# Attention weights turned by 32x32 blocks on VectorE and a round trip through DRAM, for four of eight head pairs

### What is the reference?

```python
def stick_breaking_attention(q, k, v):
    scale = HEAD_DIM ** -0.5
    for blk in range(S // SB_Q_BLOCK):
        ...
        z = jnp.einsum('bhqd,bhkd->bhqk', qb, kb).astype(jnp.float32) * scale
        past = jnp.arange(q1)[None, :] < jnp.arange(q0, q1)[:, None]
        log_1mb = jnp.where(past, jax.nn.log_sigmoid(-z), 0.0)
        rev_cs = lax.cumsum(log_1mb, axis=log_1mb.ndim - 1, reverse=True)
        log_w = jax.nn.log_sigmoid(z) + rev_cs - log_1mb
        w = jnp.where(past, jnp.exp(log_w), 0.0)
        outs.append(jnp.einsum('bhqk,bhkd->bhqd', w.astype(v.dtype), vb))
    return jnp.concatenate(outs, axis=2)

def hybrid_layer(x, w_in, w_out, ln_g, ln_b, rel_table, mixer_id):
    proj = jnp.einsum('bsd,de->bse', x, w_in)
    q, k, v, g = jnp.split(proj, 4, axis=-1)
    q, k, v = split_heads(q), split_heads(k), split_heads(v)
    o = stick_breaking_attention(q, k, v)
    o = o.transpose(0, 2, 1, 3).reshape(B, S, MIX_WIDTH)
    y = jnp.einsum('bse,ed->bsd', o * jax.nn.silu(g), w_out)
    return layer_norm(DEEPNORM_ALPHA * x + y, ln_g, ln_b)
```

### What was edited?

For pairs 0, 1, 4 and 5 TensorE no longer turns the weights. VectorE, after its multiplication, turns each 32x32 block of a chunk in place in the grid of blocks (from `take` into `keep`), one DMA (`send`) stores the chunk to DRAM, and four DMAs (`fetch`), one for each 32 partitions of the target, read the blocks back in exchanged order, in runs of 32 floats, into `take`. ScalarE and VectorE then split the turned chunk from `take` instead of from PSUM. The steps `send` and `fetch` stand in the list between the scores and the values of their pair; SyncE, which issued only the ring of weight loads, now walks the list, and issues a load at the step that frees its buffer. Two splits of queries' and gates' weights of pair group 1 (`qg_splits(1, 0, 1)`) move to an earlier place. Pairs 2, 3, 6 and 7 are turned by TensorE as before.

```diff
--- before.py
+++ after.py
@@ -90,6 +90,12 @@
 SILUS = 3
 
 
+BLOCK = 32
+BLOCKS = P // BLOCK
+BY_BLOCKS = (0, 1, 4, 5)
+BY_PE = tuple(p for p in range(PAIRS) if p not in BY_BLOCKS)
+
+
 OUT_ORDER = tuple(range(PAIRS))
 
 STORES = (slice(0, HALF), slice(HALF, 3 * DM // 4), slice(3 * DM // 4, DM))
@@ -109,6 +115,15 @@
 
     def turn(p, *chunks):
         return [(step, p, i) for i in chunks for step in ("turn_w", "turn_read")]
+
+    def read(p, *chunks):
+        return [("turn_read", p, i) for i in chunks]
+
+    def send(p, *chunks):
+        return [("send", p, i) for i in chunks]
+
+    def fetch(p, *chunks):
+        return [("fetch", p, i) for i in chunks]
 
     def v_tile(g, kt):
         return [("v", g, (kt, piece)) for piece in range(V_PIECES)]
@@ -121,15 +136,17 @@
              *qg_splits(0, 0, 1), *split(2, K_)]
 
     steps += [("v_both", 0, 0), ("v_read", 0, 0), ("v_read", 0, 1), ("qg", 0, 0), ("qg", 0, 1), *qg_splits(0, 2, 3),
-              *tile(0, 2), ("qg", 0, 2), ("qg", 0, 3), v_tile(0, 3)[0], ("turn_qg", 0, 0), ("q_read", 0, 0), *v_tile(0, 3)[1:],
-              ("v_read", 0, 3), ("z", 0, 0), ("z", 0, 1), ("turn_qg", 1, 0), *v_tile(0, 4),
-              ("k_read", 1, 0), ("v_read", 0, 4), ("z", 0, 2), ("k_read", 1, 1), ("q_read", 1, 0), *tile(0, 5),
-              *turn(0, 0, 1), ("z", 1, 0), *qg_splits(1, 0, 1), ("z", 1, 1), *v_tile(0, 6), *turn(0, 2), ("v_read", 0, 6),
-              ("z", 1, 2), ("qg", 1, 0), ("qg", 1, 1), *v_tile(0, 7), *qg_splits(1, 2, 3), ("v_read", 0, 7), ("split_w", 1, (V_, 0))]
+              *tile(0, 2), ("qg", 0, 2), ("qg", 0, 3), v_tile(0, 3)[0], ("turn_qg", 0, 0), ("q_read", 0, 0), *qg_splits(1, 0, 1),
+              *v_tile(0, 3)[1:], ("v_read", 0, 3), ("z", 0, 0), ("z", 0, 1), *send(0, 0, 1), *fetch(0, 0, 1), ("turn_qg", 1, 0),
+              *v_tile(0, 4), ("k_read", 1, 0), ("v_read", 0, 4), ("z", 0, 2), *send(0, 2), *fetch(0, 2), ("k_read", 1, 1),
+              ("q_read", 1, 0), *v_tile(0, 5), *read(0, 0), ("v_read", 0, 5), ("z", 1, 0), *read(0, 1), ("z", 1, 1),
+              *v_tile(0, 6), ("v_read", 0, 6), *read(0, 2), ("z", 1, 2), *send(1, 0, 1), *fetch(1, 0, 1),
+              ("qg", 1, 0), ("qg", 1, 1), *v_tile(0, 7), *qg_splits(1, 2, 3), *send(1, 2), *fetch(1, 2), ("v_read", 0, 7),
+              ("split_w", 1, (V_, 0))]
 
     steps += [("k", 2, (0, 0)), ("qg", 1, 2), ("qg", 1, 3), ("split_w", 1, (V_, 1)), *values(0), ("gate", 0, 0), *qg_splits(2, 0),
-              ("k", 2, (0, 1)), ("k_read", 2, 0), *turn(1, 0), ("turn_qg", 2, 0), ("q_read", 2, 0), ("k", 2, (1, 0)),
-              *turn(1, 1, 2), *qg_splits(2, 1), k_split(3, 0), ("k", 2, (1, 1)), k_split(3, 1), ("k_read", 2, 1), *values(1),
+              ("k", 2, (0, 1)), ("k_read", 2, 0), *read(1, 0), ("turn_qg", 2, 0), ("q_read", 2, 0), ("k", 2, (1, 0)),
+              *read(1, 1, 2), *qg_splits(2, 1), k_split(3, 0), ("k", 2, (1, 1)), k_split(3, 1), ("k_read", 2, 1), *values(1),
               ("gate", 1, 0), ("z", 2, 0)]
 
     steps += [("z", 2, 1), ("k", 3, (0, 0)), ("z", 2, 2), ("k", 3, (0, 1)), ("k_read", 3, 0),
@@ -141,15 +158,17 @@
               ("k", 4, (0, 1)), ("k_read", 4, 0), *turn(3, 0), ("turn_qg", 4, 0), ("q_read", 4, 0), ("k", 4, (1, 0)),
               *turn(3, 1, 2), ("split_w", 1, (V_, 3)), ("k", 4, (1, 1)), ("k_read", 4, 1), *values(3), ("gate", 3, 0), ("z", 4, 0)]
 
-    steps += [*v_tile(1, 0), ("z", 4, 1), ("z", 4, 2), ("v_read", 1, 0), *split(5, K_), *qg_splits(3, 0, 1), *tile(1, 1), *tile(1, 2),
-              *turn(4, 0, 1), *tile(1, 3), *turn(4, 2), ("turn_qg", 5, 0), ("q_read", 5, 0), ("k", 5, (0, 0)),
+    steps += [*v_tile(1, 0), ("z", 4, 1), ("z", 4, 2), *send(4, 0), *fetch(4, 0), *send(4, 1),
+              *fetch(4, 1), *send(4, 2), ("v_read", 1, 0), *split(5, K_), *qg_splits(3, 0, 1), *fetch(4, 2), *tile(1, 1), *tile(1, 2),
+              *read(4, 0, 1), *tile(1, 3), *read(4, 2), ("turn_qg", 5, 0), ("q_read", 5, 0), ("k", 5, (0, 0)),
               ("k", 5, (0, 1)), ("k_read", 5, 0), ("k", 5, (1, 0)), ("k", 5, (1, 1)), ("k_read", 5, 1), *split(6, K_),
               ("qg", 3, 0), ("qg", 3, 1), *qg_splits(3, 2, 3), *tile(1, 4), ("z", 5, 0), ("z", 5, 1), *tile(1, 5),
-              ("z", 5, 2), ("qg", 3, 2), ("qg", 3, 3), *v_tile(1, 6), ("res", 0, 0), ("split_wo", 0, 0), ("v_read", 1, 6),
+              ("z", 5, 2), *send(5, 0, 1), *fetch(5, 0, 1), *send(5, 2), *fetch(5, 2), ("qg", 3, 2), ("qg", 3, 3),
+              *v_tile(1, 6), ("res", 0, 0), ("split_wo", 0, 0), ("v_read", 1, 6),
               ("turn_qg", 6, 0), ("q_read", 6, 0), *v_tile(1, 7), ("split_wo", 1, 0), ("v_read", 1, 7)]
 
     steps += [("k", 6, (0, 0)), ("split_wo", 2, 0), *values(4), ("gate", 4, 0), ("split_wo", 3, 0), ("k", 6, (0, 1)),
-              ("k_read", 6, 0), *turn(5, 0), ("k", 6, (1, 0)), *turn(5, 1, 2), k_split(7, 0), ("split_wo", 4, 0),
+              ("k_read", 6, 0), *read(5, 0), ("k", 6, (1, 0)), *read(5, 1, 2), k_split(7, 0), ("split_wo", 4, 0),
               ("k", 6, (1, 1)), k_split(7, 1),
               ("k_read", 6, 1), *values(5), ("gate", 5, 0), ("z", 6, 0)]
 
@@ -213,6 +232,7 @@
             return ctx.enter_context(nc.semaphore(name))
 
         ps = ctx.enter_context(nc.psum_tensor("ps", [P, 8, HALF], F32))
+        blocks = nc.dram_tensor("blocks", (CHUNKS * len(BY_BLOCKS), P, HALF), F32, kind="Internal").ap()
 
         x_hi = sb("x_hi", [P, KT, SEQ], F32R)
         x_lo = sb("x_lo", [P, KT, SEQ], F32R)
@@ -301,6 +321,9 @@
         scanned = sem("scanned")
         carried = sem("carried")
         w_ready = sem("w_ready")
+        blocked = sem("blocked")
+        sent = [sem(f"sent{i}") for i in range(CHUNKS)]
+        fetched = [sem(f"fetched{i}") for i in range(CHUNKS)]
         turned = sem("turned")
         turned_hi_done = sem("turned_hi_done")
         turned_split = sem("turned_split")
@@ -402,8 +425,21 @@
             tile, slot = ((wt0, 0), (wt1, 0), (wt1, 2))[i]
             return tile[:, :, slot, :], tile[:, :, slot + 1, :]
 
+        def pe_turn(p, i):
+
+            return CHUNKS * BY_PE.index(p) + i
+
         def turn_bank(p, i):
-            return TB[(CHUNKS * p + i) % 2]
+            return TB[pe_turn(p, i) % 2]
+
+        def block_turn(p, i):
+
+            return CHUNKS * BY_BLOCKS.index(p) + i
+
+        def turn_source(p, i):
+
+            src = take[:, i, :] if p in BY_BLOCKS else ps[:, turn_bank(p, i), :]
+            return src.rearrange("p (t q) -> p t q", t=QH)
 
         def value_tiles(j):
 
@@ -484,7 +520,7 @@
                 load_w(0, QG_, u)
             sp.dma_start(ident[:, :], identity).then_inc(consts_loaded, 16)
             sp.dma_start(first[:, :], first_key).then_inc(consts_loaded, 16)
-            for at in range(RAWS, len(RING)):
+            def load_ring(at):
                 part, n, u = RING[at]
                 if RING_BEFORE[at] is not None:
 
@@ -497,6 +533,36 @@
                         sp.dma_start(raw[:, 0:HALF], x_own[:, HALF:DM]).then_inc(raw_sem(part, n, u), 16)
                 else:
                     load_w(n, part, u)
+
+            def send(p, i):
+                m = block_turn(p, i)
+
+                sp.wait_ge(blocked, m + 1)
+                sp.dma_start(blocks[m], keep[:, i, 1:]).then_inc(sent[i], 16)
+
+            def fetch(p, i):
+                m = block_turn(p, i)
+
+                sp.wait_ge(sent[i], 16 * (BY_BLOCKS.index(p) + 1))
+                source = blocks[m].rearrange("(a j) (t b q) -> b j t a q", a=BLOCKS, b=BLOCKS, q=BLOCK)
+                for b in range(BLOCKS):
+                    rows = take[b * BLOCK:(b + 1) * BLOCK, i, :].rearrange("j (t a q) -> j t a q", t=QH, q=BLOCK)
+                    sp.dma_start(rows, source[b]).then_inc(fetched[i], 16)
+
+            for at in range(RAWS, len(RING)):
+                if RING_BEFORE[at] is None or RING[RING_BEFORE[at]] == (K_, 0, 0):
+                    load_ring(at)
+            for step, p, i in STEPS:
+                if step == "send":
+                    send(p, i)
+                elif step == "fetch":
+                    fetch(p, i)
+                elif step in ("split_w", "split_wo", "res"):
+                    part, u = {"split_wo": (WO_, 0), "res": (RES_, 0)}.get(step) or i
+                    if (part, p, u) in RING_AT and (part != K_ or u == 1):
+                        for at in range(RAWS, len(RING)):
+                            if RING_BEFORE[at] == RING_AT[part, p, u]:
+                                load_ring(at)
 
             sp.wait_ge(k_done, 2 * PAIRS)
             sp.wait_ge(v_done, KT * GROUPS)
@@ -658,15 +724,16 @@
 
             def turn(p, i):
 
-                n = CHUNKS * p + i
-
-                pe.wait_ge(w_ready, n + 1)
-                if n >= 2:
-
-                    pe.wait_ge(turned_split, n - 1)
+                m = pe_turn(p, i)
+
+                pe.wait_ge(w_ready, CHUNKS * p + i + 1)
+                if m >= 2:
+
+                    before, chunk = divmod(m - 2, CHUNKS)
```

(26 more changed lines are left out.)

### Where does the old version spend its time?

How to read it: one execution, slowest core, us unless ns; L and a number is a source line. 1 busy time by engine, 2 the same in 40 slices (tenths; PEclk the granted TensorE clock), 3 DMA queues, 4 the chain that set the end, 5 groups by cost and what they waited for, 6 DMA issues and landing times.

```text
span 266.2 us, 3384 instructions; the slowest of 8 cores (264.8 to 266.2 us)
## 1 busy us (share of the span) xinstructions
PE 257.2 (97%) x1246; PEld 214.3 (81%) x1246; DVE 172.2 (65%) x261; ACT 135.7 (51%) x254; POOL 29.0 (11%) x38
## 2 busy tenths in 40 slices
PE   8999999999999999999999999999999999999990
PEld 8777888888888888888888878888888888888870
DVE  0337496318799357987977495216473556999775
ACT  2555586134776267756846272306335446587430
POOL 0450000000000021410600400000000040600200
PEclk9999999999999999999999999999999999999997
DMA  4998995500006853500632107000703231506202
GB/s 64 286 327 219 315 315 166 175 0 1 1 2 158 118 169 109 158 0 2 191 89 62 56 0 217 23 0 21 176 0 81 79 89 68 161 6 172 98 2 79
DMA packets 9087, 28.32 MB, mean 106 GB/s; under 512 B 1008, under 2 KB 1904, under 8 KB 9072
## 3 DMA queue, kind: packets, MB, share of 16 engines
q1 hardware_dynamic: 9072, 28.12, 37.9%
HBM read 27.59 MB, written 0.52 MB: 106 GB/s over the span
## 4 chain that ended last, share of the span: by engine, by line
PE 91%; DMA 4%; DVE 2%; SPq 1%; ACT 0%; issue 0%; DVEq 0%
PE ps L519 31%; PE ps L578 29%; PE ps L615 8%; PE ps L696 5%; PE ps L655 5%; PE ps L595 4%; PE ps L671 4%; PE ps L711 4%; DMA x_raw<-in_xT 4%; SPq L457 1%; PE ps L629 1%; DVE y L1071 1%; DVE x_lo L926 0%; DVE y L1099 0%; ACT x_hi L752 0%; SPq L473 0%
## 5 line engine op out<-in xcount | busy, mean ns | idle before, releaser
L519 PE MATMUL ps<-x_hi,w_hi 128*128 128x512 f32 x112 | 43.8, 401 | 0.4 <-ACT x_hi L752 0.4
L578 PE MATMUL ps<-w_hi,x_hi 128*128 128x512 f32 x112 | 44.1, 394 | 0.0
L578 PE MATMUL ps<-w_hi,x_lo 128*128 128x512 f32 x112 | 43.7, 390 | 0.0
L578 PE MATMUL ps<-w_lo,x_hi 128*128 128x512 f32 x112 | 43.6, 389 | 0.0
L519 PE MATMUL ps<-x_lo,w_hi 128*128 128x512 f32 x112 | 42.7, 392 | 0.1
L519 PE MATMUL ps<-x_hi,w_lo 128*128 128x512 f32 x112 | 42.6, 391 | 0.0
L977 DVE TENSOR_TENSOR_SCAN keep<-keep,first 128x512 f32<-128x512 f32 (+1 forms) x24 | 30.3, 1261 | 5.3 <-ACT take L841 5.2
L752 ACT ACTIVATE w_hi<-w_raw 128x1024 fp32r<-128x1024 f32 (+2 forms) x30 | 26.3, 891 | 9.6 <-DMA w_raw<-in_w_k 4.3
L752 ACT ACTIVATE vv<-ps 128x512 fp32r<-128x512 f32 x16 | 9.6, 600 | 39.4 <-PE ps L578 39.1
L434 POOL TENSOR_TENSOR o_whole<-osum 128x128 f32<-128x128 f32 x7 | 6.1, 878 | 207.8 <-DVE osum L1006 207.8
L992 DVE TENSOR_TENSOR vv<-ps,vv 128x512 fp32r<-128x512 f32 x16 | 11.0, 690 | 25.2 <-ACT vv L752 25.1
(11 more groups left out here) (108 smaller groups left out, 427.7 us busy)
## 6 DMA issues: line engine op xcount, KB each, us to landing
w_raw<-in_w_qg SPq DMA_DIRECT2D x9, 512.0 KB, 4.8
x_raw<-in_xT SPq DMA_DIRECT2D x7, 512.0 KB, 8.2
w_raw<-in_w_out SPq DMA_DIRECT2D x7, 512.0 KB, 3.7
third_raw<-in_w_qg SPq DMA_DIRECT2D x5, 512.0 KB, 5.8
w_raw<-in_w_v SPq DMA_DIRECT2D x4, 512.0 KB, 6.9
w_raw<-in_w_k SPq DMA_DIRECT2D x4, 512.0 KB, 3.6
v_raw<-in_w_v SPq DMA_DIRECT2D x3, 512.0 KB, 12.6
qg_raw<-in_w_qg SPq DMA_DIRECT2D x2, 512.0 KB, 14.5
```

What stands on the lines that cost most here:

```text
L519: mm = nc.tensor.matmul(ps[:, bank, :], w, x, start=(k == 0 and product == 0), stop=last)
L578: mm = nc.tensor.matmul(ps[:, PROJ[kt % 2], :], x, w, start=(k == 0 and product == 0), stop=(k == KT - 1 and product == 2))
```

### How fast was the old version?

| what | us |
|---|---|
| median of 3 runs | 270.19 |
| the runs | 270.19, 302.7, 268.48 |
| profiled execution, device time | 268.21 |
| its span on the slowest core | 266.2 |
| spans of the eight cores | 264.8 to 266.2 |
| PE busy | 257.2 (97%) |
| DVE busy | 172.2 (65%) |
| ACT busy | 135.7 (51%) |
| packets of the DMA queue, share of 16 engines | 37.9% |

### What did the forecast say?

The prediction took TensorE to set the time, with 91% of the span's last-ending chain on it. From about 269.3 us, less 5.3 of transposes, plus 1.7 of stalls, it gave 265.7 us, range 263 to 273.

### Faster or slower?

New time over old: 1.0253, so slower.

The changed kernel takes 275.85 us (median of 4 runs, 274.95 to 276.69) against 269.34 us for the kernel before (median of 4). The ratio is 1.0253, with a 95% interval of 1.0182 to 1.0324: slower by 2.5%.

The account below looks back on a forecast made before the run.

Parts of the forecast that it names:

- 5.3 us less TensorE work: On TensorE's path: 12 chunks, 48 transposes, taken out at 0.44 us per chunk; 5.3 us, the ceiling of the gain.
- 1.7 us of stalls: Added for waits on the round trip: a stall of 1 to 2 us at pairs 0 and 1, nearly none at 4 and 5.
- land in about 3 us: In the round trip: a chunk's store to DRAM was taken to land like the 256 KB load, in about 3 us.
- nearly no stall at pairs 4 and 5: At pairs 4 and 5: more than 34 us from z to values, against 20 to 27 us needed for three chunks.
- 6 to 8 us of the DMA engines' time: Fetching one chunk: 128 small packets on each of 16 engines, at most 23 us, estimated at a third of that.
- 0.7 us each: On VectorE: 12 block turns of 128x512, of which an engine 65% busy can hide some 0.7 us each.

### Why was the prediction wrong?

The prediction said 265.7 us (263 to 273): 5.3 us less TensorE work, plus 1.7 us of stalls. The kernel took 275.85 us, 2.5% more than before.

- **What is taken out was sized rightly.** 48 transposes at 0.11 us left TensorE's stream. In the profiled executions TensorE's busy time fell from 257.2 to 254.2 us, with 2.1 us of slower work at a lower clock in it.
- **The main cause is the round trip through DRAM in the one queue that also loads the weights.** With both DMAs left out (so that the weights stay unturned) and VectorE's block turns kept, the kernel took 0.9960 of the time before; with them 1.0253. So the DMAs cost 2.9%, about 8 us, more than the 5.3 us that were the most the change could gain. They cost it by holding weight loads back: SyncE issues in order and stands still until a store has landed, so a load whose buffer is free waits for a store that has nothing to do with it. At pair 1 the load went out at 102.33 us instead of 91.94 us, and TensorE stood for 2.8 to 5.8 us over the eight cores ahead of the scores of pair 2. With nothing changed but the place of the four fetches behind that store, the load went out at 92.71 us and the idle was 1.5 us on all cores.
- **The step that failed is the 1.7 us for stalls.** The prediction sized it by asking whether each turned chunk arrives before its own reader. That step mostly held: the last chunk of pair 1 cost 0.9 us at the values. It named late weight loads as a consequence, but did not ask which load would be due while SyncE stood at a store. In place of 1.7 us the slowest core had 10.9 us more idle than the one before (0.8 us of it at the start of the kernel, not from the change) and 2.1 us of slower matmuls; the held load alone made 5.8 us of the idle.
- **The time of a store was one part of that.** The prediction let a store land in about 3 us, as a load of 256 KB had. The median store did (2.6 us), but the one that counted took 8.22 us. It lay right behind two weight loads of 512 KB, and other stores fit that: behind one weight load one took 6.0 us, behind fetches alone 2.9 us. A quick landing does not save the load, though: with pairs 4 and 5 alone by blocks the store took 3.48 us and still held one.
- **The prediction had nearly no stall at pairs 4 and 5.** With those two pairs alone by blocks the kernel took 1.0101 of the time before: the store of pair 5's last chunk held an output weight, and TensorE stood 0.5 to 2.4 us at the scores of pair 6. In the kernel with all four pairs it stood there 0.8 us at most, besides 1.3 us for VectorE's work behind pair 4.
- **The price of the small packets came out near its size by another way.** The estimate was 6 to 8 us of the DMA engines' time for the 2048 packets of a chunk. From SyncE's first fetch of a chunk to the use of the chunk there were 5.7 us (pair 1's last) and 6.0 us (pair 0's first), but 2.6 us of it are SyncE's four issues and some 3 us the landing of the last, so that agreement is luck. In the DMA engines the packets were cheap: 27072 more packets, those of the stores among them, took (0.468 x 273.8 - 0.379 x 266.2) x 16 = 436 us of engine time, 16 ns each, so we estimate 2 us for 128 of them on one engine. Yet they matter, by what queues behind them: with the same bytes fetched in rows of 2 KB, which leaves the blocks in their old places, the kernel took 1.0126 instead of 1.0253 of the time before, and each fetch took 0.42 us of SyncE's time to issue instead of 0.62.
- **Order and packets are two parts that add up.** With the last fetches of pair 1 moved behind two weight loads the kernel took 1.0099 of the time before; with rows of 2 KB, 1.0126; with both, 0.9983, whose interval (0.9960 to 1.0006) takes in no difference, and close to the 0.9960 without a round trip. Leaving out only SyncE's wait for the store, with fetches of other data, gave 1.0133: the wait is a part, and SyncE's slow issues (3.26 us for one load) took its place. The two gains make 2.8% and both together brought 2.7%, where the 1.0253 that all are taken from is known to 0.7%. Moving the store and fetches of pair 5's last chunk behind one more weight load, on top of the move at pair 1, did not help: 1.0132, against 1.0099 without that second edit. The Trainium skill, "DMA: Bandwidth & Descriptors", section "Anatomy of one DMA — SWDGE (gpsimd) path", says that DMA engines do not wait on semaphores and that any such wait happens on the issuing sequencer. By that rule a wait for the store stops all that stands behind it in the same program; the trace agrees for SyncE, whose next issue after the store at 91.48 us was at 99.72 us.
- **VectorE's turns were not hidden.** The prediction gave 0.7 us each, which is what they take (0.71), and put them off the path because the engine is busy 65% of the time. Behind the turns of pairs 0 and 4 TensorE waited 1.2 us and 1.3 us for VectorE, in the kernel without DMAs too; at pair 0 VectorE ran without a gap for 12 us. So of 5.3 us taken out, 2.5 us were given back at once. Without the DMAs the kernel gained 1.1 us, and the 1.7 us that still lack are only in part traced, to which core is slowest.
- **A price that was not in the sum is the clock.** After the idle of 5.8 us TensorE's granted clock was 0.50, and the next 14 matmuls took 2.1 us more than such matmuls do in a full stream, about 1.8 us of it for the clock. In the profiled executions the sum closes: less 5.3, plus 10.9 of added idle on the slowest core (12.5 against 1.6), plus 2.1, makes 7.7 us; the spans differ by 273.8 - 266.2 = 7.6 us.

Still open is how much the traffic of the round trip costs by itself, apart from the issues that it holds: the DMAs were not issued from another engine's queue, and no kernel had the store alone or the fetches alone. The kernel without SyncE's wait for the store (1.0133) comes nearest, and there SyncE's issues were slow themselves.

### What carries over to other kernels?

A transfer that is added to a queue is to be priced by what stands behind it there: look up which load is issued next, how long its buffer has been free, and who reads it, and ask what a wait in that program holds. Landing times are to be taken from a stretch with the same DMAs ahead of them (8.22 us here) and not from the median (2.6 us). Where an engine is to take over work "off the path", read its busy share in the stretch of the new work, not over the span: VectorE was busy 65% of the span before, and had no gap in the 12 us that mattered after.

### What did the runs show of the hardware?

- SyncE was held 0.62 us (median) by the issue of a fetch of 512 packets of 128 B, 0.42 us by one of 32 rows of 2 KB, and 0.33 us by a load of 512 KB issued by itself. What was issued just ahead counts too: a load right behind four fetches took 0.61 us, and one behind four fetches that SyncE had not waited to issue 3.26 us.
- A store of 256 KB landed in 2.9 us behind fetches, in 6.0 us behind one load of 512 KB and in 7.5 to 8.5 us (over the eight cores) behind two; with rows of 2 KB in the fetches ahead of these loads it was 6.5 us.
- The small packets were cheap in the DMA engines: with the same bytes in rows of 2 KB, 23040 packets fewer took (0.468 x 273.8 - 0.445 x 269.7) x 16 = 130 us less of engine time, 6 ns each, and in the two kernels with the later fetches 35 us less. From issue to landing 64 KB took a median of 3.2 us in runs of 128 B, against 2.4 us in rows of 2 KB. The Trainium skill, "DMA: Bandwidth & Descriptors", section "Specifications", wants at least 512 B for line rate. The trace agrees in kind: 64 KB in runs of 128 B land later than in rows of 2 KB.
- A block turn of 128x512 floats on VectorE took 0.71 us.
- TensorE's granted clock fell from 1.00 to 0.50 within an idle stretch of 5.8 us (TensorE stopped at 108.7 us; the clock was 1.00 until 111.6 us and 0.50 from 112.0 us). Around an idle of 2.3 us it was 1.00 during the idle and fell to 0.50 about 1 us after TensorE had started again.
